# q and k projected by seven block products of a two-by-two split, and attention probabilities turned by a product with a diagonal

### What does this kernel compute?

```python
D_MODEL, SEQ, DEPTH, DEC_BATCH, DEC_SEQ = 1024, 512, 2, 8, 4
NSA_HEADS, NSA_KV_HEADS, NSA_HD, ML_W = 8, 2, 64, 512
...
# per layer: 1024 columns of zqk, for all tokens
zq, zkv, zg, zqk, zv, zo, zif = split_cols(rms_norm(x, norm_mix_g[l]) @ w_in[l])
...
# zqk then goes through a causal convolution of width 4 and silu
qk, new_buf = causal_conv(z_qk, conv_buf, conv_w, conv_b)
qk = jax.nn.silu(qk).astype(jnp.float32)
...
# attention, per branch: softmax(q k) v, weighted by the gate of the token, head and branch,
# and the branches (compressed, selected, window) added
```

### What does the change do?

The product of `zqk` is split in two on each of its three sides: two column tiles of the weights, two halves of the 1024 inputs, two halves of the tokens. Such a group has eight block products of 4 matmuls; the kernel after makes seven, from sums of weight blocks and of token blocks that VectorE forms, and VectorE adds the results together as they leave PSUM. There are four groups in a layer. The token sums are formed once a layer, the weight sums for each group ahead of it; they lie in parts of `z` that the later chunks fill and in the slot of `in4`, which is therefore given back to the loads only after `qk1`. The convolutions of a group's two tiles follow the group.

In the attention VectorE builds, for each step and head, the identity scaled in each row by gate over sum, and TensorE turns the probabilities by a product with that diagonal in place of a transpose. Both branches then add up in the same 128 columns of the output bank, and the spreading of the factors, its copy and two of three operations on the outputs go away.

```diff
                         arrived(pe, load)
+                    if len(units[i]) > 5 and units[i][6]:
+                        pe.wait_ge(sums, units[i][6])
                     if i == 0 or needs[i] > max(needs[:i]):
...
                         dve.wait_ge(prod, i + 1)
+                        for j in units[i][5] if len(units[i]) > 5 else ():
+                            dve.wait_ge(ev[units[j][2]], nth[j])
                         units[i][3](link, nc.vector, bank(i)).then_inc(ev["d"], 1)
...
             units, needs, last_of = [], [], {}
+            QK_ORDER = (1, 6, 5, 7, 2, 4, 3)
+            QK_READS = {6: (1,), 7: (6, 5), 2: (1,), 4: (7,), 3: (7,)}
+            QK_SUMS = ({6: 4, 5: 4, 7: 6, 4: 7, 3: 8}, {5: 5, 6: 6, 7: 7, 3: 8})
+            sums = sem("in_sums")
+            W2 = HALVES[0][1]
+            h0, h1 = [slice(a, a + w) for a, w in HALVES]
+            four = lambda v: v.rearrange("p (k t) -> p k t", k=4)
+            QT = {n: four(z[:, n - 1, 0:4 * W2]) for n in range(1, 5)}
+            QB = {(1, 1): hT[:, 0:4, h0], (2, 1): hT[:, 4:8, h0], (1, 2): hT[:, 0:4, h1], (2, 2): hT[:, 4:8, h1]}
+
+            def QA(s, i, j):
+                q = s % 2 + 2 * (i - 1)
+                return slot(f"qk{s // 2}").rearrange("p (k n) -> p k n", k=KT)[:, 4 * j - 4:4 * j, q * P:q * P + P]
+
+            def QS(s, n):
+                return four(slot("in4")[:, 512 * (n - 1):512 * n] if s % 2 else z[:, n - 1, 4 * W2:4 * W2 + 512])
+
+            def QC(s, i, j):
+                return zqkT[:, 4 * (s // 2) + s % 2 + 2 * (i - 1), HALVES[j - 1][0]:HALVES[j - 1][0] + W2]
+
+            def qk_products(s, m):
+                w, b = {1: (QA(s, 1, 1), QB[1, 1]), 2: (QA(s, 1, 2), QB[2, 1]), 3: (QS(s, 4), QB[2, 2]), 4: (QA(s, 2, 2), QT[4]),
+                        5: (QS(s, 1), QT[1]), 6: (QS(s, 2), QT[2]), 7: (QS(s, 3), QT[3])}[m]
+                return [((slice(0, P), W2), w[:, k, :], b[:, k, :]) for k in range(4)]
+
+            def qk_output(s, m):
+                def f(link, eng, bank):
+                    p, tt = bank[:, 0:W2], nc.vector.tensor_tensor
+                    if m in (1, 5):
+                        return nc.scalar.copy(QC(s, 1, 1) if m == 1 else QC(s, 2, 2), p)
+                    if m == 6:
+                        return tt(QC(s, 1, 2), p, QC(s, 1, 1), ALU.add)
+                    if m == 7:
+                        link(tt(QC(s, 2, 1), p, QC(s, 1, 2), ALU.add))
+                        link(tt(QC(s, 1, 2), QC(s, 1, 2), QC(s, 2, 2), ALU.add))
+                        return tt(QC(s, 2, 2), QC(s, 2, 2), QC(s, 2, 1), ALU.add)
+                    c = {2: QC(s, 1, 1), 4: QC(s, 2, 1), 3: QC(s, 1, 2)}[m]
+                    return tt(c, p, c, ALU.add)
+                return f
+
+            def qk_weight_sum(s, n):
+                a, b, op = ((QA(s, 2, 1), QA(s, 2, 2), ALU.add), (QS(s, 1), QA(s, 1, 1), ALU.subtract),
+                            (QA(s, 1, 1), QA(s, 2, 1), ALU.subtract), (QA(s, 1, 2), QS(s, 2), ALU.subtract))[n - 1]
+                nc.vector.tensor_tensor(QS(s, n), a, b, op).then_inc(sums, 1)
+
+            def qk_token_sum(n):
+                a, b = ((QB[1, 2], QB[1, 1]), (QB[2, 2], QT[1]), (QB[2, 2], QB[1, 2]), (QB[2, 1], QT[2]))[n - 1]
+                nc.vector.tensor_tensor(QT[n], a, b, ALU.subtract).then_inc(sums, 1)
+
+            def qk_first_sums(dve):
+                dve.wait_ge(in_norm.out_a, TT)
+                dve.wait_ge(in_norm.out_d, TT)
+                arrived(dve, "qk0")
+                qk_token_sum(1)
+                qk_weight_sum(0, 1)
+                dve.wait_ge(sums, 1)
+                qk_token_sum(2)
+                dve.wait_ge(sums, 2)
+                qk_weight_sum(0, 2)
+                qk_weight_sum(0, 3)
+                qk_token_sum(3)
+                dve.wait_ge(sums, 3)
+                qk_token_sum(4)
+                dve.wait_ge(sums, 4)
+                qk_weight_sum(0, 4)
+
+            def qk_sums(dve, s):
+                if s == 2:
+                    arrived(dve, "qk1")
+                for n in range(1, 5):
+                    if n in (2, 4):
+                        dve.wait_ge(sums, 4 * s + 3 + n)
+                    qk_weight_sum(s, n)
             at_tile = lambda n: in_norm.order[n]
...
                 if name[:2] == "qk":
-                    for q in range(4):
-                        c = 4 * int(name[2]) + q
-                        wt = slot(name).rearrange("p (k n) -> p k n", k=KT)
-                        for part, (a, w) in enumerate(HALVES):
-                            mms = [((slice(0, P), w), wt[:, k, q * P:q * P + P], hT[:, k, a:a + w]) for k in range(KT)]
+                    for s in (2 * int(name[2]), 2 * int(name[2]) + 1):
+                        at = len(units)
+                        for n, m in enumerate(QK_ORDER):
                             needs.append(TT - 1)
-                            units.append((name if q == 0 and part == 0 else None, mms, "ad"[c % 2],
-                                          copy_to(zqkT[:, c, a:a + w], w), name if q == 3 and part == 1 else None))
-                        last_of[f"conv{c}"] = len(units) - 1
+                            units.append((name if n == 0 and s % 2 == 0 else None, qk_products(s, m), "a" if m in (1, 5) else "d",
+                                          qk_output(s, m), name if n == 6 and s % 2 else None,
+                                          [at + QK_ORDER.index(j) for j in QK_READS.get(m, ())], QK_SUMS[min(s, 1)][m] + 4 * s
+                                          if m in QK_SUMS[min(s, 1)] else 0))
                 else:
...
             kgain = lambda r: prm[:, PRM["kn"][0] + 64 * r:PRM["kn"][0] + 64 * r + 64]
-            conv = [last_of[f"conv{c}"] for c in range(KT)]
             turned = last_of["qk1"] + 1
+            qk_first = last_of["in4"] + 1
+            CONV = [(c, s, turned + at) for c, s, at in ((0, 0, -20), (2, 0, -17), (1, 1, -13), (3, 1, -10), (4, 2, -6), (6, 2, -3),
+                                                         (5, 3, 0), (7, 3, 1))]
+            SILU = (4, 4, 4, 4, 4, 3, 2, 2)
 
...
                     act.dma_start(nT, din["nT"][bass.ds(l, 1)].rearrange("a p (h b) -> (a p) h b", h=MH)).then_inc(n_ld, 16)
-                for c in range(KT):
-                    if i == conv[c] + 1:
-                        evicted(act, conv[c])
+                for j, (c, s, at) in enumerate(CONV):
+                    if i == at:
+                        evicted(act, qk_first + 7 * s + 6)
                         w3 = PRM["cw"][0] + 4 * c + 3
...
                                              scale=prm[:, w3:w3 + 1]).then_inc(y0, 1)
-                    if i == conv[c] + 5:
-                        act.wait_ge(y1, c + 1)
+                    if i == at + SILU[j]:
+                        act.wait_ge(y1, j + 1)
                         link(nc.scalar.activation(qkT[:, c, :], qkT[:, c, :], ACT.Silu))
-                if i == turned:
+                if i == turned + 1:
                     act.dma_start(dout["convT"][bass.ds(l, 1)].rearrange("a p c t -> (a p) c t"),
...
 
-            def convolve(dve, link, c):
+            def convolve(dve, link, c, nth):
                 cw = PRM["cw"][0] + 4 * c
...
                                            zqkT[:, c, SEQ:TOK].rearrange("p (b u) -> p b u", b=DB)))
-                dve.wait_ge(y0, c + 1)
+                dve.wait_ge(y0, nth)
                 y = qkT[:, c, SEQ:TOK].rearrange("p (b u) -> p b u", b=DB)
...
                     nc.vector.tensor_copy(gain[:, 832:833], gain[:, 833:834]).then_inc(gain_used, 1)
-                if i == conv[0]:
+                if i == qk_first - 2:
+                    qk_first_sums(dve)
+                for s in range(3):
+                    if i == qk_first + 7 * s + QK_ORDER.index(7):
+                        qk_sums(dve, s + 1)
+                if i == qk_first + 7:
                     dve.wait_ge(cv_ld, 16)
                     link(nc.vector.tensor_copy(tail[:, :, :, 0:3], held.rearrange("p (c b u) -> p c b u", c=KT, b=DB)))
-                for c in range(KT):
-                    if i == conv[c] + 2:
-                        evicted(dve, conv[c])
-                        convolve(dve, link, c)
+                for j, (c, s, at) in enumerate(CONV):
+                    if i == at + 1:
+                        evicted(dve, qk_first + 7 * s + 6)
+                        convolve(dve, link, c, j + 1)
                 if i == turned + 1:
...
                     nc.vector.tensor_copy(gain[:, 832:833], gain[:, 833:834]).then_inc(rows_normed, 1)
-            projection_stage("in", units, needs, in_norm, z[:, TP, :], {"pe": pe_after, "act": act_after, "dve": dve_after})
+            projection_stage("in", units, needs, in_norm, z[:, TP, :], {"pe": pe_after, "act": act_after, "dve": dve_after}, sums)
+            read_at["in4"] = read_at["qk1"]
         kc_s = hn[:, 0, :].rearrange("p (b c) -> p b c", b=DB)
...
```

(63 more changed lines are left out.)

### What does the profiler show before the change?

How to read it: one execution, slowest core, us unless ns; L and a number is a source line. 1 busy time by engine, 2 the same in 40 slices (tenths; PEclk the granted TensorE clock), 3 DMA queues, 4 the chain that set the end, 5 groups by cost and what they waited for, 6 DMA issues and landing times. The chain is left out here.

```text
span 2349.7 us, 33601 instructions
## 1 busy us (share of the span) xinstructions
PE 2166.4 (92%) x11172; PEld 1534.6 (65%) x11172; DVE 1249.3 (53%) x2797; ACT 554.8 (24%) x1334; POOL 209.2 (9%) x405
## 2 busy tenths in 40 slices
PE   7999898878988999999989998988889889999998
PEld 5744676555454888888866446765554558888887
DVE  3554666546256555536444546665553575545444
ACT  2221323544124111100011213235531231110001
POOL 2332000221000000000022310003300000000000
PEclk9999998788988999999989999987889799999999
DMA  7545235254322211311254443443461212222222
GB/s 290 157 122 181 72 119 190 72 171 178 120 90 72 73 72 72 122 73 72 74 207 157 120 169 94 135 153 102 148 244 49 99 60 72 92 88 87 72 88 85
DMA packets 82370, 276.95 MB, mean 118 GB/s; under 512 B 14249, under 2 KB 40426, under 8 KB 67122
## 3 DMA queue, kind: packets, MB, share of 16 engines
q1 hardware_dynamic: 55826, 198.71, 24.2%
q0 software_dynamic: 14592, 58.75, 7.8%
q10 hardware_dynamic: 11808, 17.56, 2.2%
HBM read 260.28 MB, written 56.57 MB: 135 GB/s over the span
## 5 line engine op out<-in xcount | busy, mean ns | idle before, releaser
L410 PE MATMUL ps<-ring,hT 128*128 128x512 f32 (+5 forms) x1152 | 371.3, 550 | 12.3 <-ACT hT L551 6.5
L410 PEld LDWEIGHTS ps<-ring,hT 128*128 128x128 f32 (+1 forms) x1152 | 176.6, 174 | 192.0 <-issue 169.6
L2387 PE MATMUL ps<-hT,ring 128*128 128x272 f32 x1024 | 246.0, 399 | 1.8 <-DVEq L254 1.8
L2387 PEld LDWEIGHTS ps<-hT,ring 128*128 128x128 f32 x1024 | 197.9, 194 | 44.0 <-ACTq L254 2.5
L849 PE MATMUL ps<-ring 128*128 128x256 f32 (+2 forms) x768 | 205.2, 417 | 8.8 <-DVEq L254 6.9
L297 POOL DMA_DIRECT2D staged_pages<-in_cx x256 | 124.9, 488 | 913.8 <-issue 913.8
L849 PEld LDWEIGHTS ps<-ring 128*128 128x128 f32 x768 | 151.2, 204 | 45.4 <-issue 17.7
L2533 PE MATMUL ps<-ring,arena 128*128 128x256 f32 x640 | 148.3, 380 | 2.2 <-DVEq L254 2.2
L2533 PEld LDWEIGHTS ps<-ring,arena 128*128 128x128 f32 x640 | 121.3, 190 | 21.0 <-issue 4.7
L2387 PE MATMUL ps<-arena,ring 128*128 128x272 f32 x512 | 122.7, 393 | 3.5 <-DVE arena L2448 3.5
L410 PE MATMUL ps<-hT,ring 128*128 128x272 f32 x512 | 117.7, 392 | 0.0
(11 more groups left out here) (439 smaller groups left out, 3201.5 us busy)
## 6 DMA issues: line engine op xcount, KB each, us to landing
ring<-in_wst SPq DMA_DIRECT2D x52, 2048.0 KB, 8.2
staged_pages<-in_cx POOLq DMA_DIRECT2D x256, 128.0 KB, 2.3
ring<-in_kx SPq DMA_DIRECT2D x128, 64.0 KB, 1.9
ring<-in_kx POOLq DMA_DIRECT2D x128, 64.0 KB, 2.1
ring<-in_mkv SPq DMA_DIRECT2D x4, 2048.0 KB, 8.1
out_win_s<-in_win SPq DMA_DIRECT2D x16, 508.0 KB, 10.2
ring<-in_ahead SPq DMA_DIRECT2D x3, 2048.0 KB, 7.4
ring<-in_cT SPq DMA_DIRECT2D x8, 512.0 KB, 3.7
```

The source lines that it names most:

```text
L410: ins = nc.tensor.matmul(bank[rows, 0:n], a, b, start=(m < groups), stop=(m >= len(mms) - groups))
L2387: ins = nc.tensor.matmul(bank(s, m), w[:, k, :], b[:, k, :], start=(k == 0), stop=(k == 3))
```

### How fast was the old version?

| | before |
|---|---|
| time, median of 3 runs | 2342.15 us (2339.37 to 2349.24) |
| profiled execution: its own time, its span | 2351.09 us, 2349.7 us |
| TensorE (PE) busy | 2166.4 us, 92% |
| VectorE (DVE) busy | 1249.3 us, 53% |
| ScalarE (ACT) busy | 554.8 us, 24% |
| granted TensorE clock, mean | 0.945 |

### What happened to the run time?

Faster: a run takes 0.61% less time than it did.

The changed kernel takes 2333.14 us, median of 15 runs (2325.76 to 2341.74), against 2347.46 us for the kernel before (15 runs, 2339.37 to 2354.02). The ratio is 0.9939, interval 0.9928 to 0.9949: 14 us, or 0.6%, faster, with 12 to 17 us inside the interval.

The account below looks back on a forecast made before the run. The prediction took TensorE to bound the kernel where q and k are projected. It summed 2342 - 14.7 (fewer products) + 1 (VectorE) + 4 (attention) to about 2332 us, 2316 to 2347 us 8 times in 10.

Parts of the forecast that it names:

- TensorE bounds q and k: Where q and k are projected: 256 records without idle time; 16 fewer products save 7.35 us a layer, 14.7 us in all.
- VectorE becomes about as full as TensorE: In q and k: adds, weight sums and convolutions take about 13.1 us per 12.9 us group; charged 0.5 us a layer.
- the first sums and the later load of a weight chunk: Around q and k: four token sums of some 1.6 us fit beside the chunk before; the second weight chunk loads before use.
- longer turns: In the attention: 160 turns a layer become full products, 0.22 us against 0.11 each, some 17 us more TensorE work.
- the lost spreading: In the attention: TensorE loses 11.8 us busy, 3.7 us idle; ScalarE 6.0 us and 5.5 us waiting; repays most of the turns.
- the net: In the attention: longer turns less the lost spreading, estimated as 2 us a layer lost, 4 us in the sum.
- turns waiting for VectorE's diagonals: Rival, attention: with the lower clock, 32 steps a layer lose 0.45 us each, 29 us, giving 2357 us; slower by over 0.5%: 0.13.

### Why was the prediction right, and where two of its terms were mis-sized?

The kernel became 14 us faster (0.9939, interval 0.9928 to 0.9949), against a forecast of 10 us. That the time itself, 2333 us, came within about 1 us of the forecast 2332 us is partly luck: the forecast started from 2342 us, the median of 3 runs of the kernel before, which is 2347 us over 15 runs, and the gain was 4 us larger than forecast, so two errors cancel. The main cause is the 32 products of 0.46 us that TensorE no longer makes for q and k: from the first product for q and k to the end of the last the stretch went from 58.83 to 51.50 us in each of two layers, 14.7 us in all, and the kernel with that part alone gained 15.3 us by its medians (0.9936, interval 0.9917 to 0.9954; an earlier timing with 4 runs gave 0.9909). The attention's part gained nothing: alone it measured 0.9989, interval 0.9973 to 1.0004.

- **That TensorE bounds q and k, and 16 fewer products a layer are worth 7.35 us.** Right: it measured 7.33 us. It was readable ahead: 256 records back to back, with no idle time, at the higher level of the clock (granted clock 1.00). The engine without gaps gave its whole saving back here, and no other became the bound.
- **That VectorE becomes about as full as TensorE (13.1 us of work in 12.9 us) and costs half a us a layer.** The cost was not seen, and the work was less: 9.9 and 11.4 us busy in two groups of 12.8 us, in part since a weight sum took 0.69 us and not 0.75, adjacent operations overlap by up to 0.08 us, and the convolutions lag behind their group, the last of them into the stage after. TensorE stayed busy in the whole of both groups.
- **That the first sums and the later load of a weight chunk stay out of the way.** Right. The sums took 7.3 us beside the last 7.9 us of the chunk before, the token sums 1.29 us each and not 1.6, and the stretch behind q and k to the attention kept its length (331 to 337 us over eight traces, in kernels with and without the change).
- **That longer turns cost TensorE some 17 us a layer, that the lost spreading pays most of it back, and that 2 us a layer are lost.** The direction of both effects was right, each by an experiment of its own; the sizes were not. The turns took 21 to 22 us a layer more of TensorE's busy time in the changed kernel (29.6 to 51.3 us in layer two), not 17. With the transpose made a full product and nothing else, the kernel was 0.65% slower (1.0065, interval 1.0043 to 1.0087), some 15 us, and the two attention stages 17.0 us longer: about 8 us a layer. Of the 42 us that the turns added there to TensorE's work over both layers less than half shows: some 12 us of its idle time went, and its other work took some 12 us less while the granted clock rose. With the spreading dropped and nothing else, which leaves gate over sum out, the kernel was 0.7% faster (0.9932, interval 0.9907 to 0.9958), some 16 us, and the stages 10.3 us shorter in a trace of its slowest execution: 5 to 8 us a layer, of 15.5 us of busy and idle time on TensorE and 11.5 us on ScalarE that the rows gave. The mis-sized term is the net: the forecast charged 4 us, and the part alone lies between 6 us faster and 1 us slower. In the changed kernel's attention stages TensorE works 15.0 us more and is idle 13.5 us less. On top of the seven products the attention's part was 3.8 us slower by the medians of one call, with intervals that overlap, and none of that lay in the attention stages, which were 4.7 us shorter there.
- **That turns waiting for VectorE's diagonals could cost 29 us.** It did not happen: TensorE waited 3.6 us for them in layer two.

What stays open is the sign of the attention's net within some 4 us, and how much of it the clock gives. The attention stages took 299.2, 302.2 and 302.4 us in three traces with the transposes and 300.7, 298.0 and 297.7 us in three with the diagonals, so the traces don't settle it either.

### What carries over to other kernels?

Cut work where one engine has no idle time at all, and check that the engine that takes the new work stays below its length in every group. In a stage with idle time, price an addition and a removal by one run each: here the work counted from the rows overstated both two to three times (17 us a layer forecast against some 8 measured, 15.5 against 5 to 8). Where the two cancel, as with the diagonal here (some 15 us longer, some 16 us shorter, nothing measurable together), that part of a change can be left out.

### What did the runs show of the hardware?

- A float32 transpose of 128 x 128 has one record, a product with 128 columns two. Three transposes took 0.52 us and three products with the identity in their place 0.91 us, 0.13 us more each, both at a granted clock of 1.00; 272-column products run at 0.23 us a record.
- The granted clock of the attention rose with the turns made products: 0.86 and 0.88 before, 0.94 and 0.90 with that change alone, 0.91 and 0.91 in the full change. TensorE was busy in 83% of these stages before and in 87% with the products. With the spreading left out and the transposes kept it was busy in 79%, at 0.88 and 0.88. The Trainium skill, page "TensorE: Matmul & The Clock Gate", section "Part 4: PE-mode transpose", says that the full clock does not engage for work in transpose mode. The rise agrees in direction, but eight transposes in a row among other products also ran at 0.11 us each at a granted clock of 1.00, the higher level, and TensorE had more work where the clock rose: no run here separates the mode from the amount.
- The spread between executions went with the mean clock: of the 15 runs of the changed kernel the shortest (2325.76 us) had a mean granted clock of 0.960, the longest (2341.74 us) 0.953. Such a spread, 0.7%, is as large as the gain; four runs gave an interval of half a per cent.
